# The V sum of the last two tiles taken from one dense pass over the expert table

## What was changed

The first three tiles are as before. For tiles 3 and 4 no V rows are gathered. Instead, expert `128 i + j` is seen as block `i`, row `j`. For each token, DVE writes a matrix of pick by first key that holds the weight where the keys agree, and GpSimd a matrix of pick by second key that holds ones; PE multiplies the two, which gives a token's weights for all 16,384 experts as second key by first key. ACT copies these to `wide`, kept token by token (128 x 128 x 128 f32 for each tile, in memory that the dense work no longer needs). Then all of V is loaded in 128 contiguous blocks and PE adds each block to both tiles' sums with 128x128 weights `wide[t][:, :, i]`: neighbouring tokens are 128 floats (512 bytes) apart. The remaining V gathers of the third tile come once for every two U gathers. Tile 3's matrices are built between the last dots, tile 4's after them; tile 4's sum runs six blocks behind tile 3's.

```diff
+GATHERED = 3
+SUMMED = (3, 4)
+V_GROUPS = GATHERED * PICKS // GROUP
+DOT_GROUPS = 4
+BATCH = 4
+BATCHES = P // BATCH
+LEAD = 6
...
+def v_before(n):
+
+    lag, steady = GROUP + LAG, 2 * PICKS
+    if n <= lag:
+        return 0
+    if n <= lag + steady:
+        return n - lag
+    return min(GATHERED * PICKS, steady + (n - lag - steady) // 2)
...
+BUILD_FROM, BUILD_UNITS, SUM_AT = 262, 56, 300
...
+        wide = {3: carve(early, 0, P, KEYS), 4: carve(late, 0, P, KEYS)}
...
+            def second_keys(t, b):
+
+                number = BATCHES * (t - GATHERED) + b
+                if b == 0:
+                    pool.wait_ge(split_ok, t - GATHERED + 1)
+                if number == 0:
+                    pool.wait_ge(gap_in, 32)
+                    pool.wait_ge(ln2_ok, TILES)
+                    pool.wait_ge(outs_done, 16 * (1 + SAMPLE + TILES))
+                    for i in range(ST_BUFS):
+                        pool.wait_ge(st_stored[i], 16 * len(range(i, HEADS, ST_BUFS)))
+                if number >= 2:
+                    pool.wait_ge(mm_wide, number - 1)
+                for i in range(BATCH):
+                    at = slice(BATCH * b + i, BATCH * b + i + 1)
+                    last = nc.gpsimd.tensor_scalar(second_hot[number % 2][:, i, :], gap[:, :], low[t][:, at], None, ALU.is_equal)
+                last.then_inc(second_ok, 1)
+
+            def load_block(i):
+
+                if i < SLOTS:
+                    pool.wait_ge(dot_ok, TILES * PICKS - SLOTS + i + 1)
+                else:
+                    pool.wait_ge(held_used, HELD + i - SLOTS + 1)
+                pool.dma_start(row_slot[block_slot(i)], a["v"][KEYS * i:KEYS * i + KEYS, :]
+                               ).then_inc(row_in[block_slot(i)], 16)
+
+            for n in range(TILES * PICKS):
+                gather_u(n)
+                for m in range(v_before(n), v_before(n + 1)):
+                    gather_v(m)
+                for b in batches_behind(n):
+                    second_keys(3, b)
+            for b in left_batches():
+                second_keys(3, b)
+            for b in range(2):
+                second_keys(4, b)
+            for i in range(SLOTS):
+                load_block(i)
+            for b in range(2, BATCHES):
+                second_keys(4, b)
+            for i in range(SLOTS, KEYS):
+                load_block(i)
...
+            def turn_gated(t):
+
+                pe.wait_ge(wgt_ok, V_GROUPS + t - GATHERED + 1)
+                if t == 3:
+                    pe.wait_ge(ev_ps, 4 * TILES)
+                    pe.wait_ge(idx_ok, idx_total(SAMPLE))
+                    pe.wait_ge(spread_ok, V_GROUPS)
+                tr(F[2][:, P * (t - GATHERED):P * (t - GATHERED) + P], gate[:, t % 2, :], ident[:, :]
+                   ).then_inc(tr_w, 1)
+
+            def widen(t, b):
+
+                number = BATCHES * (t - GATHERED) + b
+                pe.wait_ge(first_ok, number + 1)
+                pe.wait_ge(second_ok, number + 1)
+                if number >= 2:
+                    pe.wait_ge(ev_wide, number - 1)
+                for i in range(BATCH):
+                    last = mm(F[number % 2][:, KEYS * i:KEYS * i + KEYS], second_hot[number % 2][:, i, :],
+                              first_hot[number % 2][:, i, :], start=True, stop=True)
+                last.then_inc(mm_wide, 1)
+
+            def residual_sum(t):
+
+                if t == 3:
+                    pe.wait_ge(y_done, 2 * GATHERED)
+                    pe.wait_ge(xres_in, 16 * (TILES + 1))
+                else:
+                    pe.wait_ge(dot_ok, TILES * PICKS)
+                src = h_kept if t == 3 else hbuf[:, :]
+                for c in range(2):
+                    mm(sum_of[t][:, 512 * c:512 * c + 512], ident[:, :], src[:, 512 * c:512 * c + 512],
+                       start=True, stop=False, skip_group_check=True)
+
+            def add_block(t, i):
+
+                if i == 0:
+                    pe.wait_ge(ev_wide, BATCHES * (t - GATHERED + 1))
+                if t == 3:
+                    pe.wait_ge(row_in[block_slot(i)], row_count(PLACES + i))
+                for c in range(2):
+                    last = mm(sum_of[t][:, 512 * c:512 * c + 512], wide[t][:, :, i],
+                              row_slot[block_slot(i)][:, 512 * c:512 * c + 512],
+                              start=False, stop=(i == KEYS - 1), skip_group_check=True)
+                if t == 4:
+                    last.then_inc(held_used, 1)
+                elif i == KEYS - 1:
+                    last.then_inc(rows_done, 1)
...
+            residual_sum(4)
+            turn_gated(4)
+            for b in range(BATCHES):
+                widen(4, b)
+                if b % 5 == 4:
+                    add_block(3, b // 5)
+            for i in range(LEAD, KEYS + LEAD):
+                if i < KEYS:
+                    add_block(3, i)
+                add_block(4, i - LEAD)
...
+            def copy_wide(t, b):
+
+                number = BATCHES * (t - GATHERED) + b
+                if t == 4 and b == 0:
+                    act.wait_ge(y_out, 48 * GATHERED)
+                act.wait_ge(mm_wide, number + 1)
+                copy(wide[t][:, BATCH * b:BATCH * b + BATCH, :], F[number % 2][:, :].rearrange("p (t i) -> p t i", t=BATCH)
+                     ).then_inc(ev_wide, 1)
...
+            gelu(NGROUPS - 1)
+            for b in range(BATCHES):
+                copy_wide(4, b)
+            for t in SUMMED:
+                finish_last(t)
...
+            def split(t):
+
+                dve.wait_ge(idx_ok, idx_total(t))
+                v.tensor_scalar(halves[0], turned[t], 7, None, ALU.logical_shift_right)
+                link(v.tensor_scalar(halves[1], turned[t], KEYS - 1, None, ALU.bitwise_and))
+                v.tensor_copy(high[t], halves[0])
+                link(v.tensor_copy(low[t], halves[1]))
+                v.tensor_copy(stat[:, 62:63], stat[:, 61:62]).then_inc(split_ok, 1)
+
+            def turn_gated(t):
+
+                dve.wait_ge(tr_w, V_GROUPS + t - GATHERED + 1)
+                link(v.tensor_copy(weight_t[t], F[2][:, P * (t - GATHERED):P * (t - GATHERED) + P]))
+
+            def first_keys(t, b):
+
+                number = BATCHES * (t - GATHERED) + b
+                if number == 0:
+                    dve.wait_ge(gap_in, 32)
+                    dve.wait_ge(outs_done, 16 * (1 + SAMPLE + TILES))
+                    for i in range(ST_BUFS):
+                        dve.wait_ge(st_stored[i], 16 * len(range(i, HEADS, ST_BUFS)))
+                if number >= 2:
+                    dve.wait_ge(mm_wide, number - 1)
+                for i in range(BATCH):
+                    at = slice(BATCH * b + i, BATCH * b + i + 1)
+                    last = v.tensor_scalar(first_hot[number % 2][:, i, :], gap[:, :], high[t][:, at], weight_t[t][:, at],
+                                           ALU.is_equal, ALU.mult)
+                last.then_inc(first_ok, 1)
...
+            weigh(NGROUPS - 1)
+            turn_gated(4)
+            for b in range(BATCHES):
+                first_keys(4, b)
+            for t in SUMMED:
+                finish_last(t)
```

More of the change, by code:

```diff
@@ L187, in group_at, with weighed_at @@
     return g - 1 if at == 0 and 1 <= g <= NGROUPS else None
-def finish_at(number):
-    t, at = divmod(number - V_AFTER + 1, UNITS)
-    return t - 1 if at == 0 and 1 <= t <= TILES else None
+def weighed_at(number):
+    if number == LAST_WEIGHED:
+        return V_GROUPS - 1
+    g = group_at(number, 1)
+    return None if g == V_GROUPS - 1 else g
+def v_before(n):
[5 more added lines that the diff above has]
+    return min(GATHERED * PICKS, steady + (n - lag - steady) // 2)
 def u_place(n):
-    return n if n < GROUP + LAG else 2 * n - GROUP - LAG
+    return n + v_before(n)
+V_PLACE = {v: n + 1 + v for n in range(TILES * PICKS) for v in range(v_before(n), v_before(n + 1))}
 def v_place(n):
-    return 2 * n + GROUP + LAG + 1 if n < TILES * PICKS - GROUP - LAG else n + TILES * PICKS
+    return V_PLACE[n]
+PLACES = TILES * PICKS + GATHERED * PICKS
 def row_count(place):
@@ L211, in rows_at, with finish_at, batches_at, batches_behind @@
 def rows_at(number):
-    return range(DOTS * (number - V_AFTER), DOTS * (number - V_AFTER) + DOTS) if number >= V_AFTER else ()
+    return range(v_before(DOTS * number), v_before(DOTS * number + DOTS))
+def finish_at(number):
+    rows = rows_at(number)
+    return rows[-1] // PICKS if rows and rows[-1] % PICKS == PICKS - 1 else None
+BUILD_FROM, BUILD_UNITS, SUM_AT = 262, 56, 300
+def batches_at(number):
+    at = number - BUILD_FROM
+    if not 0 <= at < BUILD_UNITS:
+        return ()
+    return range(BATCHES * at // BUILD_UNITS, BATCHES * (at + 1) // BUILD_UNITS)
+def batches_behind(n):
+    return batches_at((n - 8) // DOTS) if n % DOTS == 0 else ()
+def left_batches():
+    return range(batches_at((TILES * PICKS - 2 - 8) // DOTS)[-1] + 1 if batches_at((TILES * PICKS - 2 - 8) // DOTS)
```

(100 more changed lines are left out.)

85 lines of the change are left out of this document (48 added, 37 removed).

## What the kernel has to compute

```python
q = (xb @ w_q).reshape(blk, PEER_HEADS, 2, PEER_DK // 2)
s = jnp.einsum('thpd,hpnd->thpn', q, sub_keys)
top_s, top_i = lax.top_k(s, PEER_TOPK)          # 16 of 128 keys, twice
...
best_s, best_j = lax.top_k(cand, PEER_TOPK)     # 16 of the pairs, for each of 8 heads
expert = jnp.take_along_axis(cand_idx, best_j, axis=-1)   # first key * 128 + second key
g = jax.nn.softmax(best_s.astype(jnp.float32), axis=-1).astype(xb.dtype)
u = jnp.take(u_tab, expert, axis=0)
a = jax.nn.gelu(jnp.einsum('td,thkd->thk', xb, u), approximate=False) * g
v = jnp.take(v_tab, expert, axis=0)
return jnp.einsum('thk,thkd->td', a, v)
```

## Baseline

| what | value |
|---|---|
| median of 3 runs | 1956.37 us |
| profiled execution's span | 1959.1 us |
| PE busy | 1551.5 us (79%) |
| weight loads (PEld) | 620.6 us (32%) |
| DVE busy | 1240.8 us (63%) |
| GpSimd (POOL) busy | 1230.6 us (63%) |
| moved by DMA | 765.32 MB, mean 391 GB/s |

### One profiled run, no edit

How to read it: one execution, slowest core, us unless ns; L and a number is a source line. 1 busy time by engine, 2 the same in 40 slices (tenths; PEclk the granted TensorE clock), 3 DMA queues, 4 the chain that set the end, 5 groups by cost and what they waited for, 6 DMA issues and landing times.

```text
span 1959.1 us, 18953 instructions
## 1 busy us (share of the span) xinstructions
PE 1551.5 (79%) x6535; PEld 620.6 (32%) x6535; DVE 1240.8 (63%) x3197; ACT 271.9 (14%) x650; POOL 1230.6 (63%) x1302
## 2 busy tenths in 40 slices
PE   7997869977789868896878767778997766666677
PEld 4573435632243622242343512124454000000010
DVE  1489876599765776367744788975458954544420
ACT  2321212101131011011211001021111000000000
POOL 0125575666777665567776676774676777677773
PEclk9999889987899989898988977887898676666679
DMA  8869999999999999999999999999899999999998
GB/s 308 290 237 396 364 409 409 386 409 391 410 409 410 409 405 410 410 377 410 409 387 409 409 409 409 402 398 392 338 409 409 409 409 409 410 410 409 409 409 320
DMA packets 219744, 765.32 MB, mean 391 GB/s; under 512 B 26592, under 2 KB 34336, under 8 KB 218624
## 3 DMA queue, kind: packets, MB, share of 16 engines
q0 software_dynamic: 186608, 686.24, 88.4%
q1 hardware_dynamic: 30640, 74.94, 10.2%
q10 hardware_dynamic: 2400, 2.92, 0.4%
HBM read 756.81 MB, written 7.19 MB: 390 GB/s over the span
## 4 chain that ended last, share of the span: by engine, by line
PE 30%; DMA 29%; DVE 21%; POOL 13%; issue 6%; ACT 2%; SPq 0%; DVEq 0%; POOLq 0%; ACTq 0%
DMA rows<-in_v,pair_idx 22%; PE acc L1088 9%; DVE rows L1822 8%; POOL rows L718 7%; POOL rows L708 6%; DMA rows<-in_u,eidx 5%; PE F L765 4%; PE F L1017 3%; PE F L979 3%; PE F L940 2%; DVE work L1701 1%; DVE work L1709 1%; PE F L895 1%; DVE work L1703 1%; DVE work L1761 1%
## 5 line engine op out<-in xcount | busy, mean ns | idle before, releaser
L1088 PE MATMUL acc<-rows,spread_w 128*32 128x512 f32 x2560 | 778.3, 742 | 305.1 <-DMA rows<-in_v,pair_idx 304.3
L1822 DVE CUSTOM_DVE_ANT_0 rows<-rows,xps 128x1024 f32<-128x1024 f32 x640 | 763.2, 1218 | 398.2 <-DMA rows<-in_u,eidx 396.0
L708 POOL DMA_INDIRECT rows<-in_u,eidx x640 | 606.7, 948 | 330.3 <-issue 159.3
L718 POOL DMA_INDIRECT rows<-in_v,pair_idx x640 | 612.6, 957 | 295.5 <-issue 155.5
L1088 PEld LDWEIGHTS acc<-rows,spread_w 128*32 128x32 f32 x2560 | 112.6, 119 | 860.7 <-DMA rows<-in_v,pair_idx 705.5
L1017 PE MATMUL F<-work,wblk 128*128 128x128 f32 x640 | 81.7, 284 | 13.5 <-DMA wblk<-in_w_q 11.4
L1017 PEld LDWEIGHTS F<-work,wblk 128*128 128x128 f32 x640 | 76.2, 197 | 30.1 <-issue 16.5
L765 PE MATMUL F<-wblk,work 128*128 128x512 f32 (+1 forms) x192 | 81.8, 574 | 2.7 <-ACT work L1216 2.7
L979 PE MATMUL F<-w_o_all,work 128*128 128x512 f32 x160 | 76.2, 625 | 4.5 <-ACT work L1325 2.5
L765 PE MATMUL F<-wblk,keys_all 128*128 128x512 f32 (+1 forms) x96 | 48.4, 589 | 15.7 <-ACT work L1216 14.2
L1017 PEld LDWEIGHTS F<-work,w_q_kept 128*128 128x128 f32 x480 | 56.9, 198 | 10.9 <-issue 10.1
(11 more groups left out here) (276 smaller groups left out, 1435.6 us busy)
## 6 DMA issues: line engine op xcount, KB each, us to landing
wblk<-in_w_in SPq DMA_DIRECT2D x40, 512.0 KB, 6.8
wblk<-in_w_q SPq DMA_DIRECT2D x40, 512.0 KB, 7.8
rows<-in_u,eidx POOLq DMA_INDIRECT x640, 11.2
rows<-in_v,pair_idx POOLq DMA_INDIRECT x640, 11.4
rows<-in_w_in POOLq DMA_DIRECT2D x4, 2048.0 KB, 12.7
rows<-in_w_q POOLq DMA_DIRECT2D x10, 512.0 KB, 13.6
w_o_all<-in_w_o SPq DMA_DIRECT2D x8, 512.0 KB, 7.6
w_q_kept<-in_w_q SPq DMA_DIRECT2D x6, 512.0 KB, 12.7
```

The costliest lines, as they stand in the source:

```text
L708: nc.gpsimd.indirect_dma_start(row_slot[u_place(n) % SLOTS], None, a["u"], bass.IndirectOffsetOnAxis(eidx[:, t % 2, pick:pick + 1], 0)).th ...
L718: nc.gpsimd.indirect_dma_start(row_slot[v_place(n) % SLOTS], None, a["v"], bass.IndirectOffsetOnAxis(pair_idx[:, t % 2, item:item + 1], 0) ...
L1088: last = mm(acc[lo:lo + ROPE, 512 * c:512 * c + 512], spread_w[:, g % 2, at:at + ROPE], row_slot[v_place(q) % SLOTS][:, 512 * c:512 * c + ...
L1822: v.tensor_tensor_reduce(row_slot[at % SLOTS], row_slot[at % SLOTS], xps[:, :], 1.0, 0.0, ALU.mult, ALU.add, dots[:, g % 2, k:k + 1]).then ...
```

## Measured

Change in run time: +15.3%.

The kernel went from 1955.82 us to 2260.44 us (medians of four runs each); the ratio is 1.1535 (95% interval 1.1483 to 1.1586). The forecast was 2180 us, within 2120 to 2310.

A forecast was written before the change was run, and what follows sets the result against it. Transfers were taken to bound the kernel where the change acts, and PE's matmuls the new pass. Dots ending at 1655 + build 60 + pass 441 + ending 20 = 2176 us; predicted 2180 us, range 2120 to 2310.

The forecast's parts named there:

- The shape's price: In the pass: each f32 matmul costs 0.883 us as in the output projection, so 500 of them make 441 us.
- Norm and store: After the pass: norm and store add some 15 us, counted as 20 us in the sum with a few of slack.
- A faster kernel if PE keeps pace with the blocks: In the pass: PE follows the blocks at 1.28 us each, giving about 1890 us; chance of a faster kernel 0.04.
- The 512-byte stride as a risk upward: In the pass: weight loads at this stride would show if they cost over twice as much, so the range leans up.
- The last dots: From U row 512: 152 gathers take 195 us and compares may add 10 us, so the U dots end near 1655 us.
- before U row 512: Between U rows 304 and 512: about 104 V gathers fall away, 133 us of transfer, counted as 110 us because DVE is busy.
- The build of the second tile's weights: Between last dots and pass: batches of compares, matmul and copy, two at a time, estimated at 60 us.

## Review

### Why the prediction was right, and where its sum was off

**The main cause.** The pass over the table is bound by PE. For each of 128 blocks it needs four f32 matmuls of 128x128 by 128x512, two for each tile. They ran at 0.858 us each (429 us for the last 500) and a granted clock of 1.00, PE busy for 150 of 150 us, so a block takes 3.43 us and the pass 429 us, while the block's own transfer needs only 1.28 us at the gathers' 409 GB/s. What the change takes away is worth less: at its last dot the kernel after is only 226 us ahead of the end of the kernel before. With 252 of the pass's 512 matmuls left out and every transfer kept, the kernel took 2041.0 us in place of 2260.4, which is 219 us less, and 252 x 0.858 is 216. With the pass in bf16 it took 1973.6 us, and its weight loads waited for transfers instead.

**The shape's price was read from another stage: right.** The prediction took 0.883 us for the matmul from the output projection, where PE is uninterrupted as well. The pass showed 0.858: for the 500 matmuls behind the first six blocks that makes 429 us, not 441. Norm and store took 6 us, where 15 to 20 were allowed.

**A faster kernel if PE keeps pace with the blocks: did not happen.** The prediction gave 1890 us for that case. PE was the slower of the two by a factor of 2.7 (3.43 against 1.28 us a block). The number itself was not absurd: with a bf16 pass, bf16 compares on DVE and two blocks to a slot, where PE does keep pace, the kernel took 1893.9 us.

**The 512-byte stride as a risk upward: no effect.** In the pass the weights of neighbouring tokens lie 512 bytes apart, and for this the range leaned up, to 2310 us. With contiguous weights the kernel took 2258.1 us, inside the 2256.5 to 2267.4 us of the kernel after. One load fell from 295 to 190 ns, but a matmul's record starts only every 429 ns in the stream, and either load hides behind it. The time did come out 80 us above the forecast, but for another reason, the next one: that the room upward was there for it is luck.

**The last dots, forecast to end near 1655 us: they ended at 1733.** This is the term that was mis-sized, by 78 us. Some 27 us of it stand before U row 512 (the start of the last tile's dots), reached at 1478 and not at 1451. The prediction took DVE into account there, but perhaps not enough: from 1390 to 1478 us DVE was busy for 85 of 88 us. No run tested this stretch. The other 51 lie after it: 255 us and not 205. The prediction summed 152 gathers at 1.28 us of transfer and added 10 us for the compares on GpSimd and DVE. But GpSimd issues the gathers, 0.96 us each, and its 128 compares of 0.605 us (75.7 us) stand in the same queue. The stretch has 215.6 us of GpSimd work in 261 us, and 25 us more of issue gaps before its U gathers alone. With 90 of these 128 compares left out the dots ended 38 us sooner; with all of them moved to DVE, 31 us sooner, 5 of them before that row. The rest is read from the traces and not tested: DVE's own compares took 40 us there beside 167 us of dots, together 207 us, as much as the prediction gave the whole stretch, and with GpSimd relieved the stretch still took 219 us.

**The build of the second tile's weights, 60 us forecast, 86 measured.** The same cause. GpSimd's compares take 73 us there, at 0.604 us each, and it is busy for 80 of 86 us. With a quarter of the compares left the build took about 53 us, though PE then also ran it at a higher granted clock. The two misses (78 and 26 us) less some 25 us that pass and ending gave back are the 79 us between the sum of 2176 us and the span of 2254.7.

The Trainium skill (GPSIMD Engine Reference, section 4.1, "Engine selection") calls GpSimd "roughly line-rate" on elementwise work with one input. Here it took 604 ns for a 128x128 compare with one scalar, while DVE took 361 to 365 ns in the build for a compare and a product of the same shape, so here GpSimd was slower by a factor of 1.7. One width does not tell a rate from a fixed cost, so this does not refute the page; for compares of this size the measurement decides.

### What to carry to other kernels

Trading sparse transfers for a dense pass moves the limit to whoever consumes the stream. Before counting the megabytes saved, set the consumer's time for one block (here 3.43 us on PE) against its transfer (1.28 us). Here the data type decided, not the layout of the weights: with a bf16 cast in the transfer and bf16 matmuls the kernel took 1973.6 us, which is still 0.9% above the kernel before; with the compares moved from GpSimd to DVE as well it took 1936.2 us, and 1911.9 us with these in bf16 too. The price is that V and its weights are rounded to bf16. And an engine that issues the gathers is not free for side work merely because its busy share is about 60%: 90 compares of 0.6 us fewer on GpSimd ended the last gathers' stretch 38 us sooner.

### What the hardware showed that was not expected

- A stationary operand read with a 512-byte stride loads in 295 ns and a contiguous one in 190 ns (128x128 f32), and neither shows behind matmul records that start every 429 ns.
- A transfer from memory that casts f32 to bf16 kept the pace of the reads: 1.22 us for each block of 0.52 MB of f32, no slower than the 1.28 us of a gather.
- DVE's 128x512 `tensor_tensor` with a repeated operand took 0.69 us in bf16 as in f32, while the 128x128 `tensor_scalar` with a compare and a product took 0.32 us in bf16 and 0.36 us in f32 (one record; in bf16 they overlap in part).
- TensorE's granted clock was 0.57 on average over the last dots, close to the level of 1.2 GHz, where PE was busy for 106 of 261 us, and 1.00 through the pass. The build's batches ran in between at 0.79. Eight records of 128x128 f32 matmuls took 2.05 us in stretches at 0.50 and 1.16 us at 1.00.
